# More blocks in seven-product form, and g_ret applied on the way out of the transpose

### Which function is being tuned?

```python
x = x + 0.5 * mo(2) * _rms(_swiglu(hh, w_ffn1_in, w_ffn1_out), g_norm[1])
...
r = rc * lax.rsqrt(jnp.mean(rc * rc, axis=-1, keepdims=True) + EPS)
r = r.transpose(0, 2, 1, 3).reshape(B, L, RET_V) * g_ret.astype(jnp.float32)
ret_out = (jax.nn.silu(g.astype(jnp.float32)) * r).astype(h.dtype) @ w_ret_br
...
x = x + 0.5 * mo(8) * _rms(_swiglu(hh, w_ffn2_in, w_ffn2_out), g_norm[5])

def _swiglu(h, w1, w2):
    a, b = jnp.split(h @ w1, 2, axis=-1)
    return (jax.nn.silu(a) * b) @ w2
```

### What was edited?

`FIRST7` goes from 8 to 6 for the first feed-forward and from 11 to 8 for the second, so five more blocks are computed by `seven`. The lists of steps around them are rearranged: the first feed-forward starts with four blocks of tile 0 instead of five, the modulation of tile 1 is put ahead of the fourth of them, and the transpose of chunk 7 is issued by TensorE between the two halves of that block. The eight `tsum` steps are spread over six `hid` steps of tile 2 in the first feed-forward, and over eight in the second. In the mixer, VectorE no longer multiplies the 16 weight tiles by g_ret (`gain`); ScalarE's copy of the transposed retention output, one operation of 1024 columns for each chunk, becomes eight of 128 columns, each with its own column of g_ret as scale.

```diff
--- before.py
+++ after.py
@@ -141,7 +141,7 @@
     return (0, 1) if G == 0 else (2,)
 
 
-FIRST7 = {0: 8, 2: 11}
+FIRST7 = {0: 6, 2: 8}
 
 
 PLAIN = 2
@@ -184,16 +184,19 @@
     on("mod", 0, 0, 2)
     on("col", 3)
     on("mod", 0, 0, 3)
-    for c in range(4, 8):
+    for c in range(4, 6):
         on("sq", 0, c)
         on("pre", 0, c)
-    for i, (j, t) in enumerate([(j, 0) for j in range(5)] + [(j, 1) for j in range(5)] + [(j, t) for j in range(5, 8) for t in range(2)]):
+    for i, (j, t) in enumerate([(j, 0) for j in range(4)] + [(j, 1) for j in range(4)] + [(j, t) for j in range(4, 6) for t in range(2)]):
+        if i == 3:
+            for q in range(4):
+                on("mod", 0, 1, q)
         on("hid", 0, j, t)
         if i < 4:
             on("T", 0, i + 4)
-        if i == 3:
-            for q in range(4):
-                on("mod", 0, 1, q)
+        if i < 2:
+            on("sq", 0, i + 6)
+            on("pre", 0, i + 6)
         if 5 <= i < 9:
             on("sq", 0, i + 3)
             on("pre", 0, i + 3)
@@ -203,14 +206,16 @@
             for q in range(4):
                 on("mod", 0, 2, q)
             on("tab")
-        if i == 12:
+    for j in range(FIRST7[0]):
+        on("hid", 0, j, 2)
+        if j == 0:
             on("rs")
-        if i == 13:
+            on("tsum", 0, 0, 0)
+        if j == 1:
             on("ada", 2)
-    for j in range(8):
-        on("hid", 0, j, 2)
-        on("tsum", 0, j // 4, j % 4)
-        if j >= 6:
+        for i in ((1,), (2,), (3, 4), (5,), (6,), (7,))[j]:
+            on("tsum", 0, i // 4, i % 4)
+        if j >= 4:
             on("ssum", 0, j + 2)
     for n in range(steps7(0)):
         on("seven", 0, n)
@@ -366,26 +371,24 @@
             on("UB", 9)
             on("hid", 2, 1, 0)
             on("UB", 8)
-    for j in range(7):
-        if j < 4:
-            on("W", 1, 8 + j)
-        if 2 <= j < 6:
-            on("sq", 2, 6 + j)
-            on("pre", 2, 6 + j)
-        if j < 4:
-            on("post", 1, 8 + j)
-        on("hid", 2, 4 + j, 0)
-        if j >= 3:
-            on("T", 2, 5 + j)
-        if j == 6:
+    for i in range(8):
+        if i < 4:
+            on("W", 1, 8 + i)
+        if 1 <= i < 5:
+            on("sq", 2, 7 + i)
+            on("pre", 2, 7 + i)
+        if i < 4:
+            on("post", 1, 8 + i)
+        if i in (2, 3, 4, 6):
+            on("T", 2, 11 if i == 6 else 6 + i)
+        if i == 6:
             for q in range(4):
                 on("mod", 2, 2, q)
-        on("hid", 2, 4 + j, 1)
-    for i, j in enumerate([4 + i for i in range(7)] + [0, 1, 2, 3]):
+        on("hid", 2, 4 + i // 2, i % 2)
+    for i, j in enumerate([4, 5, 6, 7, 0, 1, 2, 3]):
         on("hid", 2, j, 2)
-        if i >= 3:
-            on("tsum", 2, (i - 3) // 4, (i - 3) % 4)
-        if i >= 9:
+        on("tsum", 2, i // 4, i % 4)
+        if i >= 6:
             on("ssum", 2, i + 2)
     for n in range(steps7(2)):
         on("seven", 2, n)
@@ -745,6 +748,10 @@
                         mm(ps[32 * q:32 * q + 32, b, 0:256], cT32[:, k, :], w[:, k * 256:(k + 1) * 256], k == 0, k == 7, *names)
 
             def T(L, cidx):
+                if (L, cidx) != (0, 7):
+                    transposed(L, cidx)
+
+            def transposed(L, cidx):
                 group = ("T_ps", L, cidx)
                 if (L, cidx) == (1, 7):
                     b, before = banks.give(banks.at(("T_ps", 1, 5)), 1, group, ("hT", 1, 7))
@@ -769,6 +776,8 @@
                 fill = early and (t == 1 or j > 1) and t < 2
                 at, before = banks.give(2, 1, a, ("silu", L, j, t)) if fill else banks.take(a, ("silu", L, j, t))
                 feat(a, at, before, name, 0, rhs, ready, False)
+                if (L, j, t) == (0, 3, 0):
+                    transposed(0, 7)
                 at, before = banks.give(3, 1, b, ("hid", L, j, t)) if fill else banks.take(b, ("hid", L, j, t))
                 feat(b, at, before, name, 128, rhs, ready, t == (1 if early and t < 2 else 2))
 
@@ -1002,7 +1011,7 @@
                 b, before = banks.take(("gs_ps", e, t), ("sig_s", e, t))
                 feat(("gs_ps", e, t), b, before, ("gt", G, e), 128, hx, [], last)
                 b, before = banks.take(("ret_ps", e, t), ("m_r", e, t))
-                feat(("ret_ps", e, t), b, before, ("br", G, e), 0, lambda k: rgT_[G][:, k, gt], [("rgT", 4 * t + 3), ("gain", G, e)], False)
+                feat(("ret_ps", e, t), b, before, ("br", G, e), 0, lambda k: rgT_[G][:, k, gt], [("rgT", 4 * t + 3)], False)
                 b, before = banks.take(("sg_ps", e, t), ("m_s", e, t))
                 feat(("sg_ps", e, t), b, before, ("br", G, e), 128, lambda k: su_[G][:, k, gt], [("su", 7, t)], last)
 
@@ -1028,7 +1037,7 @@
                     feat((nm + "_ps", e, t), b, before, ("br", 0, e), c0, rhs, list(ready), c0 > 0 and t == 1)
 
                 def ret(t):
-                    branch("ret", 0, t, lambda k: rgT_[0][:, k, gtile(0, t)], ("rgT", 4 * t + 3), ("gain", 0, e))
+                    branch("ret", 0, t, lambda k: rgT_[0][:, k, gtile(0, t)], ("rgT", 4 * t + 3))
 
                 def sg(t):
                     branch("sg", 128, t, lambda k: su_[0][:, k, gtile(0, t)], ("su", 7, t))
@@ -1173,7 +1182,7 @@
                 a.activation(out=r2, in_=r2, func=AF.Silu).then_inc(*m.up("act_tile", ("s12", L, n)))
 
             def seven(L, n):
-                plain = [("hid", L, 7 if L == 0 else 3, 2), junk_by[0]] if n < 2 else []
+                plain = [("hid", L, FIRST7[0] - 1 if L == 0 else 3, 2), junk_by[0]] if n < 2 else []
                 x, y_ = ps[:, banks.at(("X", L, n)), 0:384], ps[:, banks.at(("Y", L, n)), 0:384]
                 for w in m.need("act", ("P1", L, n), *plain, *([("hlo", L, n - 2)] if n >= 2 else [])):
                     a.wait_ge(*w)
@@ -1246,7 +1255,11 @@
                 src = ps[:, banks.at(("rgT_ps", cidx)), :].bitcast(BF16)
                 for w in m.need("act", ("rgT_ps", cidx), ("sg_ps", 7, 1) if G else ("y_ps", 0, 11)):
                     a.wait_ge(*w)
-                a.activation(out=rgT_[G][:, :, tok(G, cidx)], in_=src.rearrange("p (e q) -> p e q", q=128), func=AF.Copy).then_inc(*m.up("act_tile", ("rgT", cidx)))
+                for w in m.need("act", ("cols",)):
+                    a.wait_ge(*w)
+                for e in range(8):
+                    ins = a.activation(out=rgT_[G][:, e, tok(G, cidx)], in_=src[:, e * 128:(e + 1) * 128], func=AF.Identity, scale=cols[:, e:e + 1])
+                ins.then_inc(*m.up("act_tile", ("rgT", cidx)))
 
             def g(G, cidx):
                 free = {0: ("y_ps", 0, 11), 1: ("st_x", 11), 8: ("vn", 6), 9: ("st_x", 19)}.get(cidx, ("rg", cidx - 2))
@@ -1553,7 +1566,7 @@
 
             def tsum(L, p, i):
                 lo, hi = slice(768 * p, 768 * p + 384), slice(768 * p + 384, 768 * p + 768)
-                free = [("b_ps", L, 7 if L == 0 else 3, 2) if p else ("b_ps", L, 7 if L == 0 else 10, 1)] if i == 3 else [("pre_ssq", L, 11), ("T_ps", L, 11)]
+                free = [("b_ps", L, FIRST7[0] - 1 if L == 0 else 3, 2) if p else ("b_ps", L, FIRST7[L] - 1, 1)] if i == 3 else [("pre_ssq", L, 11), ("T_ps", L, 11)]
                 if L == 2:
                     free += [("st_s", 21), ("Sfbf", 11), ("Sf", 11)]
                 for w in m.need("dve", ("hm", L, 1, 7), ("hm", L, 2, 7), ("xn", L, 11), *free, *([("tsum", L, p, i - 1)] if i else [])):
@@ -1734,14 +1747,6 @@
                     v.wait_ge(*w)
                 v.tensor_scalar(out=vn_(cidx), in0=src, scalar1=mv[:, i, 0:1], scalar2=rn[:, i, 0:1], op0=ALU.subtract, op1=ALU.mult).then_inc(*m.up("dve_tile", ("vn", cidx)))
 
-            def gain(G, e):
-
-                name = ("br", G, e)
-                w8 = Wt[slots.num[name] % NSLOT][:].rearrange("p (k n) -> p k n", n=256)[:, :, 0:128]
-                for w in m.need("dve", ("w", name), ("cols",)):
-                    v.wait_ge(*w)
-                v.tensor_tensor(out=w8, in0=w8, in1=cols[:, 0:8].unsqueeze(2).to_broadcast([128, 8, 128]), op=ALU.mult).then_inc(*m.up("dve_tile", ("gain", G, e)))
-
             def sp(G, e, t):
                 nt = len(tiles(G))
                 i2 = (e * nt + t) % 2
@@ -1757,8 +1762,6 @@
                 v.tensor_tensor(out=su_[G][:, e, gtile(G, t)], in0=half, in1=tmp3[:, i, :], op=ALU.mult).then_inc(*m.up("dve_tile", ("su", e, t)))
                 if e == 7:
                     t1_by[0] = ("su", e, t)
-                if t == tiles(G)[-1] and e >= 6:
-                    gain(G, e - 6)
 
             def gsum(i):
                 used = [("rgT_ps", 7), ("uf_ps", 7), ("kq_ps", 7), ("sc_ps", 7), ("vn", 7)]
@@ -1797,8 +1800,6 @@
                     op(rr, rr, ps[:, banks.at(("ret_ps", e, t)), :], ALU.mult, ("m_r", e, t), ("ret_ps", e, t), ("sig_r", e, t))
                     op(ss, ss, ps[:, banks.at(("sg_ps", e, t)), :], ALU.mult, ("m_s", e, t), ("sg_ps", e, t), ("sig_s", e, t))
```

(4 more changed lines are left out.)

### What does the profiler show before the change?

How to read it: one execution, slowest core, us unless ns; L and a number is a source line. 1 busy time by engine, 2 the same in 40 slices (tenths; PEclk the granted TensorE clock), 3 DMA queues, 4 the chain that set the end, 5 groups by cost and what they waited for, 6 DMA issues and landing times.

```text
span 1201.7 us, 19313 instructions; the slowest of 8 cores (1194.7 to 1201.7 us)
## 1 busy us (share of the span) xinstructions
PE 1138.0 (95%) x6442; PEld 578.8 (48%) x6442; DVE 710.9 (59%) x1273; ACT 452.4 (38%) x771; POOL 306.0 (25%) x459
## 2 busy tenths in 40 slices
PE   1599999999999989999999999999999999999996
PEld 1344466664444545545444454554444446664442
DVE  0235577772342889868766476666434256776864
ACT  1444244451232536642233264452123224552222
POOL 3310333330113124422322242322112022430122
PEclk9999999999999999999999999999999999999999
DMA  8991975943338953348996479589975392733232
GB/s 175 201 217 24 151 127 101 183 71 115 105 106 163 232 108 86 62 79 129 183 176 110 88 204 206 109 155 161 169 156 127 76 152 60 125 62 96 106 141 88
DMA packets 44017, 155.72 MB, mean 130 GB/s; under 512 B 5624, under 2 KB 5904, under 8 KB 43920
## 3 DMA queue, kind: packets, MB, share of 16 engines
q0 software_dynamic: 27312, 97.66, 48.8%
q1 hardware_dynamic: 14880, 50.53, 12.7%
q10 hardware_dynamic: 1728, 6.29, 1.4%
HBM read 226.93 MB, written 25.19 MB: 210 GB/s over the span
## 4 chain that ended last, share of the span: by engine, by line
PE 85%; DVE 5%; DMA 5%; issue 2%; ACT 2%; POOL 0%; SPq 0%; DVEq 0%; ACTq 0%; POOLq 0%
PE ps L665 83%; DMA sb_W<-w_all 3%; DMA sb_U<-x_in 2%; PE ps L760 1%; DVE sb_Sa L1654 0%; ACT sb_U L1223 0%; PE ps L937 0%; DVE sb_hT L1417 0%; DVE sb_Sb L1654 0%; DVE sb_W L1464 0%; PE ps L973 0%; DVE sb_hT L1447 0%; ACT sb_Sfbf L1234 0%; ACT sb_U L1218 0%; SPq L1954 0%
## 5 line engine op out<-in xcount | busy, mean ns | idle before, releaser
L665 PE MATMUL ps<-sb_hT,sb_W 128*128 128x512 bf16 (+1 forms) x1948 | 415.5, 366 | 9.0 <-DMA sb_W<-w_all 6.8
L665 PEld LDWEIGHTS ps<-sb_hT,sb_W 128*128 128x128 bf16 x1948 | 189.3, 99 | 203.3 <-issue 21.3
L665 PE MATMUL ps<-sb_W,sb_U 128*128 128x512 bf16 x918 | 202.9, 379 | 0.0
L1846 POOL DMA_DIRECT2D sb_W<-w_all x186 | 103.3, 561 | 291.0 <-PE ps L665 273.1
L665 PE MATMUL ps<-sb_W,sb_hT 128*128 128x512 bf16 x768 | 171.1, 379 | 1.0 <-DVE sb_U L1440 0.7
L665 PEld LDWEIGHTS ps<-sb_W,sb_U 128*128 128x128 bf16 x918 | 89.3, 98 | 105.2
L665 PEld LDWEIGHTS ps<-sb_W,sb_hT 128*128 128x128 bf16 x768 | 74.0, 98 | 86.3 <-issue 2.6
L665 PE MATMUL ps<-sb_U,sb_W 128*128 128x512 bf16 (+1 forms) x512 | 112.0, 369 | 0.6 <-DVE sb_W L1743 0.6
L1854 POOL TENSOR_SCALAR sb_ssq<-sb_ssq 128x1 f32<-128x1 f32 x72 | 22.1, 307 | 303.1 <-ACT sb_junk L1132 123.4
L1440 DVE TENSOR_TENSOR sb_U<-sb_tmp,ps 128x512 bf16<-128x512 f32 x57 | 38.9, 685 | 85.0 <-PE ps L665 68.5
L665 PEld LDWEIGHTS ps<-sb_U,sb_W 128*128 128x128 bf16 x512 | 50.0, 98 | 56.2 <-issue 1.1
(11 more groups left out here) (270 smaller groups left out, 1516.6 us busy)
## 6 DMA issues: line engine op xcount, KB each, us to landing
sb_W<-w_all POOLq DMA_DIRECT2D x186, 512.0 KB, 11.6
xs<-sb_xb SPq DMA_DIRECT2D x24, 512.0 KB, 3.3
sb_xb<-xs SPq DMA_DIRECT2D x24, 512.0 KB, 4.5
sb_U<-x_in SPq DMA_DIRECT2D x12, 512.0 KB, 18.6
sb_xb<-x_in SPq DMA_DIRECT2D x12, 512.0 KB, 4.2
y_out<-sb_xb SPq DMA_DIRECT2D x11, 512.0 KB, 2.9
st_out<-sb_Sb ACTq DMA_DIRECT2D x6, 512.0 KB, 9.2
st_out<-sb_Sa ACTq DMA_DIRECT2D x5, 512.0 KB, 6.5
```

Of the source, the lines that this page charges most:

```text
L665: ins = pe.matmul(out, lhsT=lhsT, rhs=rhs, start=start, stop=stop, skip_group_check=again)
L1846: g.dma_start(out=Wt[i % NSLOT][:], in_=w_all[WIDX[key]]).then_inc(*m.up(f"w{i % NSLOT}", ("w", name), step=16))
```

### How fast was the old version?

| | before |
|---|---|
| median of 3 executions | 1206.48 us |
| all three | 1204.06, 1206.48, 1359.22 us |
| profiled execution, its own time | 1203.26 us |
| span of its slowest core | 1201.7 us |
| spans of the eight cores | 1194.7 to 1201.7 us |
| TensorE busy | 1138.0 us (95%) |
| VectorE busy | 710.9 us (59%) |
| ScalarE busy | 452.4 us (38%) |
| GpSimd busy | 306.0 us (25%) |
| chain that ended last | PE 85%, DVE 5%, DMA 5%, issue 2%, ACT 2% |

### What happened to the run time?

Change in run time: -1.0%.

The changed kernel takes 1193.4 us (median of 4 executions, 1193.32 to 1193.94), the kernel before 1206.48 us (median of 3, 1204.06 to 1207.54). The ratio is 0.990, with a 95% interval of 0.9882 to 0.9917: 12 us less, by the interval 10 to 14 us. Executions in a slower state of the chip, such as one of before of 1359.22 us, are left out of every time and ratio given here. The profiled execution went from 1203.26 to 1193.46 us, the span of its slowest core from 1201.7 us (core 5) to 1191.6 us (core 7), the median core from 1198.9 to 1191.4 us. The eight spans lay 7 us apart before and lie 2.3 us apart now, so part of the gain is that the slow cores came down to the others.

The account below looks back on a forecast made before the run. TensorE was taken to bound the kernel nearly everywhere. Five blocks 6.3 us, plus start 2, minus g_ret 2, gave 6.3 us off 1206.5: about 1200 us, range 1192 to 1205.

Parts of the forecast that it names:

- Five blocks save 6.3 us: Feed-forward blocks: 10.2 us plainly, 9.0 us in seven-product form; five changed blocks take 6.3 us off the critical path.
- The start gains 2 us: Start of first feed-forward: 2.8 us of waiting for the fifth block's weights go, second token tile needed sooner; 2 us gained.
- g_ret costs 2 us: Retention stretch: ScalarE's 2.24 instead of 1.02 us a chunk delays VectorE through normalisation; 0.2 us a chunk, 2 us lost.
- The way to slower: Retention chain: all twelve chunks' whole 1.2 us falls on it, 14.7 us, and the start gains nothing; kernel takes 1215 us.
- the 20.5 us taken from VectorE: Moving g_ret takes 20.5 us from VectorE where it had room; TensorE waited little for it, and no gain was counted.

### Why was the prediction right, and where its terms were not?

The direction and the range (1192 to 1205 us) held: 1193.4 us. But the forecast gain was 6.3 us and the measured one 12, so the sum saw only half of it. The products were sized well; the start was sized too low and the cost of moving g_ret too high, and as both misses point the same way they add up. **The main cause of the measured outcome is the five blocks in seven-product form, 6.7 us, and next to it the new start of the first feed-forward, 3.7 us in the account of the two slowest cores; the move of g_ret changed nothing beyond about 0.3 us.**

- *Five blocks save 6.3 us, because a block costs 10.2 us plainly and 9.0 us in seven products, with the other engines keeping up.* Right. The first feed-forward's stretch of such blocks grew by 18.2 us for two, the second's by 26.8 us for three, against 10.35 us for a plain block (48 products at 0.216 us): 2.5 + 4.2 = 6.7 us. With the second feed-forward alone changed, three blocks, the kernel took 1198.2 against 1202.7 us. TensorE stays busy for 20.00 of 20 us with 125 products of 384 columns in that form, with VectorE at 15 and ScalarE at 10. On this the Trainium skill states, on the page "TensorE: Matmul & The Clock Gate", in the section "Wait — 56ns, not 53.3ns?", that matmuls at the full clock start N / 2.4 GHz and about 2.5 ns apart, 215.7 ns for 512 columns; the trace agrees, with 0.216 us. Counting starts in a window, as the prediction did (0.213 and 0.160 us), is 1.5% low in both forms, and the difference suffers little.

- *The start gains 2 us, since the wait for the fifth block's weights goes.* Too small, and this is the step that failed most: the wait for weights was only one of three losses. The largest on average was on every core and had nothing to do with weights. ScalarE and VectorE each execute their list in order, and in both lists the work that clears the first blocks' PSUM banks stood behind work on chunk 7, which waited for late rows of x: ScalarE's pass over the first block ran at 57.2 us behind the squares of chunk 7, VectorE's product at 59.2 us behind its normalisation. TensorE lost 1.3 to 3.2 us ahead of the fourth block by it, and four of eight cores then worked at the 1.2 GHz level for a while, 1.7 us more. The chain of waits that the prediction read said only "weights until 66.77 us", because it follows the wait that ended last; the wait at 58 to 60 us is hidden behind it. The changed list puts the squares and the normalisation of chunks 6 and 7 behind the first two blocks, which the prediction did not mention. With these alone put back ahead of the first block, that delay was back on all eight cores and the plain stretch of the median core took 74.1 instead of 71.0 us, as long as with the whole old start (74.0); which of the two queues does most was not tried. With the whole old start put back the kernel took 1197.8 us, 0.9959 of before instead of 0.9907. With the new start alone it took 1199.6 against 1202.7 us. And since the time is that of the slowest core, a loss that differs from core to core counts with its largest value: the stretch of plain blocks took 92.3 to 97.5 us before and, with two blocks fewer, 70.9 to 72.3 after.

- *g_ret costs 2 us: ScalarE gets 1.2 us more in a chunk period of 8.6 us, and it reaches VectorE by the normalisation.* The size came out, in part by luck, and the price was not right. Eight operations of 128 columns take 2.17 us, estimated 2.24, at 280 ns each. One takes 389 ns, and they start about 0.25 us apart; the estimate left out both, and the two cancel. On one such operation the Trainium skill says, on the page "ScalarE: Activation LUTs", in the section "What ACT_TABLE_LOAD costs", 186 ns and 0.833 ns a column and about 93 ns for a scale that is read through a pointer; an estimate by it is 386 ns, and the trace agrees with 389 ns. But in the retention stretch nothing waited for it: the six periods took 50.5 us on the median core, with VectorE's version back 50.3. ScalarE rose from 13.7 to 16.5 of 20 us and TensorE stayed at 18.9 of 20, so ScalarE was still ready when the next transposed keys came: ahead of its twelve copies of them it idled 22.9 us in all, before as after. With g_ret put back on the weights the kernel took 1192.9 us (0.9916 of before, against 0.9907 with the move), which the uncertainty of some 2 us doesn't tell from no difference. The same number shows, within that uncertainty, that the 20.5 us taken from VectorE were worth nothing, as the prediction had it.

- *The way to slower, 14.7 us by the twelve chunks*, did not come, for the same reason.

The account closes: 6.7 for the products, 3.7 for the start, 0.3 lost in the mixer give the 10.1 us between the two slowest cores of the profiled executions. The runs' time moved by somewhat more, 12 us with an interval of 10 to 14, and by 11.2 us in a later set of executions of both kernels. The rest is the spread among the cores, as the spans of every execution show. Averaged over the executions, the median of the eight cores gained and the slowest gained, in us:

```
                                  median core   slowest core
five blocks and g_ret, old start      6.7            4.9
new start alone                       2.4            3.1
second feed-forward alone             4.4            4.5
the whole change                      9.5           11.4
```

On the median core the parts add up (6.7 and 2.4 make 9.1). On the slowest core they do not, as it lay 2.5 to 3.2 us above the median core in the kernel before, 4.3 above it with the old start put back, and 1.2 above it in the changed kernel. The terms for the start, for g_ret and for three of the blocks are shown by runs of their own, that for the two blocks of the first feed-forward by the traces.

### What carries over to other kernels?

Read the queue of each in-order engine at a start where data trickle in: an operation that waits for a late load also holds up everything behind it, and the engine that suffers (here TensorE, for a PSUM bank) is another one. Where two engines take turns on a bank, both queues count. A chain of waits names only the last cause; list all gaps of the bounding engine in the stretch, on all cores, before a term is sized. Here 1.15 us of work added to ScalarE in each period cost 0.03 us, though it brought that engine to 83% busy; compare the periods, not the busy shares.

### What did the runs show of the hardware?

TensorE's clock has spells at its 1.2 GHz level that hit some cores and not others, and they move the total. Apart from the one at the start, there is one near 812 us (815 to 818 in the kernel before), between retention and the spatial gate of the second group, after two waits of 0.6 and 1.2 us ahead of small products (on the slowest core before, at 815 and 816 us). The changed kernel's core 0, in its second trace, and the same core with chunks 6 and 7 put back:

```profile
810.00:820.00 10.00, 9.66 (x49) 4.79 (x51) 5.91 (x9) 1.88 (x4) 2.92 (x6) 0.83 0.85 131
```

```profile
810.00:820.00 10.00, 8.24 (x50) 4.13 (x50) 7.29 (x12) 2.52 (x5) 4.65 (x8) 1.00 0.77 145
```

The clock of 0.83 costs 1.7 us there. It came on 3 of 8 cores before, on 5 of 8 in both traces of the changed kernel, and on none when chunks 6 and 7 were put back, where four cores had the one at the start. In the changed kernel's second trace the five cores that had it span 1189.6 to 1190.4 us, the three without it 1187.6 to 1188.3. So a delay of 3 us in one place can come out as 1 us in the total. What decides on which core it comes was not tried and stays open.
